# Gate and up weights with two neighbouring features per partition

### What does this kernel compute?

```python
h = x + mixer_gmlp(rmsnorm(x, norm_mix_g), ...)
y = rmsnorm(h, norm_ffn_g)
probs = softmax(y @ router_w)              # 16 experts, each token takes 2
for each expert e, for its tokens xb:      # rows of y
    hid = silu(xb @ w_gate[e]) * (xb @ w_up[e])    # (n, 2048) @ (2048, 1024)
    yb = hid @ w_down[e]                           # (n, 1024) @ (1024, 2048)
out = rmsnorm(h + sum of weight * yb, final_g)
```

### What was edited?

A gate or up unit now holds on partition p the features 256m + 2p and 256m + 2p + 1, one run of 8 KB in memory. Everything that meets these features follows the new order: the transposes of the gathered rows and of the residual take every other column, the router's weights and the gain of the second norm are loaded in that order, the gain by a load of its own (in runs of two floats) in place of its rows in the first transposed block.

```diff
-        gate_v = w_gate[0].rearrange("e (k p) c -> p e k c", p=P)
-        up_v = w_up[0].rearrange("e (k p) c -> p e k c", p=P)
+        gate_v = w_gate[0].rearrange("e (m p s) c -> p e m (s c)", p=P, s=2)
+        up_v = w_up[0].rearrange("e (m p s) c -> p e m (s c)", p=P, s=2)
...
-            sp.dma_start(vec_raw[KD:2 * KD, :], norm_ffn_g[0].rearrange("(k p) -> k p", p=P)).then_inc(vecs_loaded, 16)
...
+                if p == 2:
+                    sp.dma_start(ffn_gain[:, :].rearrange("p (m s) -> p m s", s=2),
+                                 norm_ffn_g[0].rearrange("(m p s) -> p m s", p=P, s=2)).then_inc(router_loaded, 16)
...
-                    src = w[:, expert, 2 * m:2 * m + 2, :]
-                    dst = dst.rearrange("p (k c) -> p k c", k=2)
-                    if not isinstance(expert, int):
-                        dst = dst.unsqueeze(1)
+                    src = w[:, expert, m, :]
...
-                    act.dma_start(rw[:, :, :], router_w.rearrange("(k p) e -> p k e", p=P)).then_inc(router_loaded, 16)
+                    act.dma_start(rw[:, :, :].rearrange("p (m s) e -> p m (s e)", s=2),
+                                  router_w.rearrange("(m p s) e -> p m (s e)", p=P, s=2)).then_inc(router_loaded, 16)
...
-                gain = vec_cols[:, KD + 8 * g:KD + 8 * g + 8].rearrange("p (h s) -> p s h", h=2)
+                gain = ffn_gain[:, 8 * g:8 * g + 8].rearrange("p (h s) -> p s h", h=2)
...
+            def every_other(cols, s):
+
+                return cols.rearrange("p (n s) -> p s n", s=2)[:, s, :]
+
+            def transpose_h2_pair(dst, g):
+
+                for s in range(2):
+                    for b in range(NB):
+                        last = T.transpose(dst[:, s * SEQ + b * P:s * SEQ + (b + 1) * P],
+                                           every_other(x[:, b, g * SEQ:(g + 1) * SEQ], s), ident[:, :])
...
-                    last = T.transpose(bank[6 + jj][:, g * P:(g + 1) * P], x_row[:, g * P:(g + 1) * P], ident[:, :])
+                    pair = x_row[:, g // 2 * SEQ:(g // 2 + 1) * SEQ]
+                    last = T.transpose(bank[6 + jj][:, g * P:(g + 1) * P], every_other(pair, g % 2), ident[:, :])
```

More of the change, by code:

```diff
@@ L65, in hybrid_trunk_kernel @@
         ident = sb("ident", [P, P])
-        vec_cols = sb("vec_cols", [P, 2 * KD + HEADS])
+        vec_cols = sb("vec_cols", [P, KD + HEADS])
+        ffn_gain = sb("ffn_gain", [P, KD])
         rw = sb("rw", [P, KD, E])
@@ L89, in hybrid_trunk_kernel @@
         xg_t = scratch[:, 1024:2048].rearrange("p (b k n) -> p b k n", b=2, k=2)
-        vec_raw = scratch[0:2 * KD + HEADS, 2048:2176]
+        vec_raw = scratch[0:KD + HEADS, 2048:2176]
         mix.close()
@@ L261, in _ @@
             sp.dma_start(vec_raw[0:KD, :], norm_mix_g[0].rearrange("(k p) -> k p", p=P)).then_inc(vecs_loaded, 16)
-            sp.dma_start(vec_raw[KD:2 * KD, :], norm_ffn_g[0].rearrange("(k p) -> k p", p=P)).then_inc(vecs_loaded, 16)
-            sp.dma_start(vec_raw[2 * KD:2 * KD + HEADS, :], a_b_s[0]).then_inc(vecs_loaded, 16)
+            sp.dma_start(vec_raw[KD:KD + HEADS, :], a_b_s[0]).then_inc(vecs_loaded, 16)
             def load_x(c):
@@ L296, in load_unit @@
                     m, w = unit // 2, (gate_v, up_v)[unit % 2]
-                    src = w[:, expert, 2 * m:2 * m + 2, :]
-                    dst = dst.rearrange("p (k c) -> p k c", k=2)
-                    if not isinstance(expert, int):
-                        dst = dst.unsqueeze(1)
+                    src = w[:, expert, m, :]
                 else:
                     src = down_v[:, expert, unit - 2 * PIECE_UNITS, :]
-                    if not isinstance(expert, int):
-                        dst = dst.unsqueeze(1)
+                if not isinstance(expert, int):
+                    dst = dst.unsqueeze(1)
                 sp.dma_start(dst, src).then_inc(unit_loaded[slot_of(unit)], 16)
@@ L406, in _ @@
             act.wait_ge(vecs_transposed, 1)
-            nc.scalar.copy(vec_cols[:, :], bank[0][:, 0:2 * KD + HEADS]).then_inc(vecs_ready, 1)
+            nc.scalar.copy(vec_cols[:, :], bank[0][:, 0:KD + HEADS]).then_inc(vecs_ready, 1)
             for g in range(KD // 2):
@@ L616, in gate_head @@
                     last = V.scalar_tensor_tensor(out=u[:, b, cols], in0=bank[h % 4][:, b * HD:(b + 1) * HD],
-                                                  scalar=vec_cols[:, 2 * KD + h:2 * KD + h + 1],
+                                                  scalar=vec_cols[:, KD + h:KD + h + 1],
                                                   in1=u[:, b, cols], op0=ALU.add, op1=ALU.mult)
@@ L668, in _ @@
             dve.wait_ge(consts_ready, 1)
-            dve.wait_ge(router_loaded, 32)
+            dve.wait_ge(router_loaded, 48)
             V.tensor_tensor(rwg[:, :, 0:E], rw[:, :, :],
-                            vec_cols[:, KD:2 * KD].unsqueeze(2).to_broadcast([P, KD, E]), ALU.mult)\
+                            ffn_gain[:, :].unsqueeze(2).to_broadcast([P, KD, E]), ALU.mult)\
              .then_inc(rwg_ready, 1)
@@ L864, in keep_warm @@
                     T.matmul(bank[bank_no][:, 0:P], ident[:, :], ident[:, :], start=True, stop=True)
-            pe.wait_ge(vecs_loaded, 48)
-            rows = 2 * KD + HEADS
+            pe.wait_ge(vecs_loaded, 32)
+            rows = KD + HEADS
             T.transpose(bank[0][:, 0:rows], vec_raw, ident[0:rows, 0:rows]).then_inc(vecs_transposed, 1)
@@ L876, in transpose_pair @@
                                            src[:, b, k * P:(k + 1) * P], ident[:, :])
+                return last
+            def every_other(cols, s):
[5 more added lines that the diff above has]
+                                           every_other(x[:, b, g * SEQ:(g + 1) * SEQ], s), ident[:, :])
                 return last
@@ L971, in _ @@
                     for g in range(4):
-                        transpose_pair(bank[4 + g], x, g).then_inc(h2_transposed, 1)
+                        transpose_h2_pair(bank[4 + g], g).then_inc(h2_transposed, 1)
             final_set = SET_OF[PIECES_IN + 1]
@@ L986, in _ @@
                     pe.wait_ge(h2_ready, 6 + g)
-                transpose_pair(bank[4 + g], x, 4 + g).then_inc(h2_transposed, 1)
+                transpose_h2_pair(bank[4 + g], 4 + g).then_inc(h2_transposed, 1)
             pe.wait_ge(h2_ready, 8)
```

### What did one profiled run look like?

The page is one execution under the profiler, slowest core; times in us unless marked ns, Lnnn a source line. Parts: engine busy times, 40 slices in busy tenths (PEclk is TensorE's granted clock), DMA queues, the critical chain, the costliest instruction groups (busy, mean ns, idle before and its releaser), DMA issues.

```text
span 1276.1 us, 13384 instructions
## 1 busy us (share of the span) xinstructions
PE 1167.8 (92%) x5217; PEld 545.5 (43%) x5217; DVE 390.5 (31%) x589; ACT 155.5 (12%) x231; POOL 6.4 (1%) x26
## 2 busy tenths in 40 slices
PE   7699999999999999999988898999898899989886
PEld 5488888887333333333333233333233333333322
DVE  4577788776402121021112020211202020211123
ACT  1032001012110110101011010101010101010002
POOL 0000000000000000000000000000000000000000
PEclk9799999999999999999999999999999999999998
DMA  9655554596899999999999999999999999999995
GB/s 336 229 183 196 198 181 149 183 350 264 351 368 417 359 421 413 419 415 417 417 416 418 414 420 412 422 410 423 409 423 411 422 412 420 415 418 416 416 418 246
DMA packets 106709, 460.28 MB, mean 361 GB/s; under 512 B 9368, under 2 KB 10944, under 8 KB 90048
## 3 DMA queue, kind: packets, MB, share of 16 engines
q1 hardware_dynamic: 103296, 458.28, 90.6%
q10 hardware_dynamic: 3392, 1.71, 0.5%
HBM read 457.86 MB, written 2.10 MB: 360 GB/s over the span
## 4 chain that ended last, share of the span: by engine, by line
PE 76%; DMA 16%; DVE 3%; ACT 2%; ACTq 2%; issue 1%; SPq 0%; DVEq 0%
PE bank L1064 26%; PE bank L1105 17%; DMA ring<-in_moe_w_up 14%; PE bank L889 7%; PE bank L891 7%; PE bank L890 7%; PE bank L1040 6%; PE bank L1020 3%; ACTq L417 2%; DMA more_slots<-in_moe_w_up 1%; PE bank L1093 1%; DVE sil L821 1%; DVE sil L819 1%; ACT sil L506 1%; ACT sil L509 1%
## 5 line engine op out<-in xcount | busy, mean ns | idle before, releaser
L1064 PE MATMUL bank<-ring,xg 128*64 128x512 f32 x1664 | 402.9, 595 | 38.5 <-DMA ring<-in_moe_w_up 38.5
L1064 PEld LDWEIGHTS bank<-ring,xg 128*64 128x64 f32 x1664 | 126.3, 137 | 275.5 <-issue 241.1
L889 PE MATMUL bank<-w_hi,act_hi 128*128 128x512 f32 x384 | 153.8, 400 | 13.2 <-DVE w_lo L572 12.3
L891 PE MATMUL bank<-w_hi,act_lo 128*128 128x512 f32 x384 | 151.6, 395 | 0.0
L890 PE MATMUL bank<-w_lo,act_hi 128*128 128x512 f32 x384 | 151.4, 394 | 0.0
L1105 PE MATMUL bank<-ring,sil 128*64 128x512 f32 x640 | 140.0, 592 | 0.0
L793 DVE TENSOR_TENSOR acc<-acc,bank 128x512 f32<-128x512 f32 x136 | 85.8, 682 | 144.4 <-PE bank L1040 143.7
L572 DVE TENSOR_TENSOR w_lo<-ring,w_hi 128x1024 fp32r<-128x1024 f32 x96 | 117.7, 1226 | 3.3
L1064 PE MATMUL bank<-more_slots,xg 128*64 128x512 f32 x384 | 112.7, 592 | 1.1 <-DMA more_slots<-in_moe_w_up 1.1
L803 DVE COPY x_row<-bank 128x512 f32<-128x512 f32 x16 | 11.1, 691 | 308.5 <-PE bank L1020 307.4
L1040 PE MATMUL bank<-y,back 64*128 64x512 f32 x272 | 93.9, 635 | 0.0
(11 more groups left out here) (160 smaller groups left out, 470.9 us busy)
## 6 DMA issues: line engine op xcount, KB each, us to landing
ring<-in_moe_w_gate SPq DMA_DIRECT2D x112, 1024.0 KB, 18.3
ring<-in_moe_w_up SPq DMA_DIRECT2D x96, 1024.0 KB, 18.4
ring<-in_moe_w_down SPq DMA_DIRECT2D x80, 1024.0 KB, 20.2
more_slots<-in_moe_w_up SPq DMA_DIRECT2D x32, 1024.0 KB, 18.2
more_slots<-in_moe_w_down SPq DMA_DIRECT2D x32, 1024.0 KB, 17.6
ring<-in_a_w_in SPq DMA_DIRECT2D x31, 1024.0 KB, 5.3
ring<-in_a_w_out SPq DMA_DIRECT2D x16, 1024.0 KB, 5.4
more_slots<-in_moe_w_gate SPq DMA_DIRECT2D x16, 1024.0 KB, 17.9
```

The lines of the kernel that those rows point to most:

```text
L889: T.matmul(dst, hi, wh, start=(k == 0), stop=False)
L891: last = T.matmul(dst, lo, wh, start=False, stop=(k == KD - 1))
L1064: ins = T.matmul(bank[c][at:at + TOK, :], xg[:, 2 * m + s, :], slot(slot_of(2 * m + up))[:, s * F + c * BANK:s * F + (c + 1) * BANK], star ...
```

### How fast was the old version?

| what | value |
|---|---|
| time, median of 3 runs | 1279.2 us (1278.59 to 1279.28) |
| time of the profiled execution | 1276.1 us (its span; no other time of it is given) |
| PE busy | 1167.8 us (92%) |
| chain that ended last | PE 76%, DMA 16% (up units 14% + 1%) |
| products of gate and up, L1064 | 402.9 us + 112.7 us busy |
| products of down, L1105 | 140.0 us + 70.1 us busy |
| DMA read from HBM | 457.86 MB, 360 GB/s over the span |
| gate unit, from issue to landing | 18.3 us |
| router weights (128 KB), from issue to landing | 24.9 us |

### What happened to the run time?

The edit saved 1.6% of the run time.

The changed kernel takes 1259.34 us, the median of four runs (1257.75 to 1261.97), against 1279.24 us of the kernel before (1278.59 to 1279.92). The ratio is 0.9842, with a 95% interval of 0.9830 to 0.9854: 19.9 us less. The profiled execution after has a span of 1259.9 us; it was the longest of the four (1261.97 us), so the spans of the two profiles differ by 16.2 us only.

A forecast was written before the change was run, and what follows sets the result against it. The weight stream was taken to bound the expert loop, TensorE close behind. Longer gate and up runs would save 1.6 us a round, 21.5 us over 13.6 rounds, nearly all reaching the end: 1257.5 us, range 1249 to 1268.

The forecast's parts named there:

- the weight stream bounds the rounds: Expert loop: each round reads 24 units of 1 MB in 60.4 us at 417 GB/s; TensorE could run one in 56.4.
- the packet size sets the rate: Gate and up loads: 8 KB packets move at 426 GB/s, 4 KB packets at 410, as read in one trace.
- The size of that term: Expert loop: gate and up take 39.4 us in place of 40.9, 1.6 us a round, 21.5 us over 13.6 rounds.
- the 426 GB/s of the down stretch: Rate read where the loop's packets are 8 KB, taken as what gate and up would reach with 8 KB runs.
- its way to the other side: 426 GB/s belongs to the down stretch, stream stays at 410, gain's runs delay mixer weights some 4 us: 1283 us; slower 0.04.
- the rest of the change weighs little: Outside the weight stream: what is added, transposes and the gain's load, is small; one small load leaves the start.
- the load that was dropped: Start of the kernel: one small load leaves; no size given.
- the gain's new 8-byte runs: Second norm's gain, loaded in the mixer, where the DMA moves only about 200 GB/s: counted as small.
- the transposes of every other column would stay inside TensorE's slack: Gathered rows in the expert loop: even at twice their time, transposes fit the 4 us a round TensorE waits.

### Why the prediction came out right, with two errors that cancelled

The change made the kernel faster by 19.9 us, and the main cause is the longer run of the gate and up weights. Put alone into the kernel before, it took 1265.3 us (1280.5 beside it); taken alone out of the changed kernel, it left 1274.0 us. Sixteen of the 24 MB of each round now move in 8 KB packets, the stream rises from 417 to 424 GB/s, and a round that the stream bounds takes 59.36 us in place of 60.42. Over the 13.6 rounds that fit in 410 to 1230 us, in which the stream runs with hardly a gap, that makes 14.4 us: a product and not a reading, but putting the long runs in gave 15.2 us and taking them out cost 14.6. The other 5.5 us come from the start: the loop over the experts begins that much earlier, mainly because ScalarE stands for a shorter time at the issue of a small load. In the two profiled executions, only 16.2 us apart, 5.5 us lie ahead of the loop and 10.7 in it; in the one after, TensorE lost 1.7 us at 414 to 417 us, where the granted clock was 0.50 (1.2 GHz) behind a short wait for the activation; in the one before it was 1.00 there.

- That the weight stream bounds the rounds, with TensorE close behind, was right for the loop from about 650 us on. TensorE's waits for up units in 700 to 1180 us shrank from 32.0 to 21.2 us and did not vanish, so the stream is still what ends last. From the loop's start to 650 us TensorE waited for no unit in either trace: its rounds took about 55 us, on units that had been loaded ahead. The faster stream counts there too, since from about 430 us on it runs without a pause, but it shows only later, when the units loaded ahead are used up.
- That the packet size sets the rate was right. With all weights in 4 KB runs the loop moved 413 GB/s and the kernel took 1286.7 us; with all in 8 KB runs it moved 424. Holding fewer units under way (gate units landing after 20.9 us in place of 23.6) left it at 424, and the down units, in 8 KB runs both times, moved at 428 GB/s before and 427 after, though more was under way after.
- The size of that term was off: 1.6 us a round was forecast, 1.06 was measured, 14.4 us in all in place of 21.5. (The two times that the forecast subtracted, 40.9 and 39.4 us, differ by 1.5, which would make some 20.9 us.) The step that failed is the use of the 426 GB/s of the down stretch as the rate that gate and up would have. The two stretches that were compared differ in packet size and in the part of the round: with 4 KB packets throughout, the part that carries down moves 416 GB/s and the part that carries gate and up 411; with 8 KB throughout, 427 and 423. Like for like, gate and up go from 411 to 423: 16.78 MB take 40.8 us and then 39.7, 1.2 us less, near the measured 1.06. The forecast had this as its way to the other side, that the 426 GB/s belong to the down stretch; of the 16 GB/s that it read between the two stretches, 4 to 5 do. What slows the stream in that part was not tried.
- That the rest of the change weighs little was wrong: a gain at the start was missed. The forecast named the load that was dropped, and looked at the gain's new 8-byte runs, but passed over the router's weights, whose runs double from 64 to 128 B. ScalarE issues these and then the 8 KB of the router's bias, and stood at the issue of the bias for 20.05 us before and 14.57 after; the cast behind it held up TensorE for 12.3 us and then for 7.2. The first product of the loop came at 311.98 us in place of 317.50, of which some 0.9 us are due to what comes ahead of the router's loads. That the longer runs are what shortened the stop is likely, but no run changed the router's load alone. With the bias load moved to the other queue in the kernel before, and nothing else changed, ScalarE did not stop there at all and the kernel took 1265.3 us, 15.2 less than before.
- That the transposes of every other column would stay inside TensorE's slack held: their weight loads rose from a median of 141 to 208 ns each, eight in a round, about 0.5 us, where TensorE waits some 2.7 us a round for the stream even now. The gain's 8-byte runs held nothing up that the trace shows.

So 21.5 us forecast from one source became about 14.4 from it and 5.5 from another, and 1257.5 us stood close to 1259.3 for a reason that is only in part the one given. That the two errors nearly cancelled is luck.

The Trainium skill, "DMA: Bandwidth & Descriptors", section "Bandwidth", gives 425 GB/s for a 16 MB load by one core whose neighbour is idle. The Trainium skill, same page, "Where 436 GB/s comes from", says that for transfers between HBM and SBUF the memory side binds at about 358, a figure that the section "Bandwidth" gives for both cores of a pair streaming. The trace of this one core agrees with the first figure, 424, and lies above the second. The Trainium skill, same page, section on the iDMA fabric, has 408.7 GB/s for one core's stream of 1 MiB loads in 4 KiB rows; here it is 413 with nothing but such rows, and the measurement decides.

### What carries over to other kernels?

In a stream-bound loop the run per partition is worth a look even at 4 KB: here 8 KB gave 2.7% more rate (413 to 424 GB/s), for a new order of features that costs the rest of the kernel next to nothing. Two rates read from one trace are comparable only if they come from the same part of the loop: the part alone made 4 to 5 GB/s here, a quarter or more of the 16 that were read as the effect of the run. And every load whose pattern a change touches is worth a line in the sum, above all one with thousands of short runs ahead of a compute engine's other work: here the time was seen at a later issue of that engine, and not at the load itself.

### What did the runs show of the hardware that was not expected?

- The issue of a small load can hold a compute engine for long: ScalarE stood 20.05 us at one behind a load of 2048 runs of 64 B, and 14.57 us behind one of 1024 runs of 128 B with the same bytes (two other loads stood ahead on the same queue both times). The engine's own instructions waited meanwhile.
- The wait that followed also cost clock: after 12.3 us of standing idle TensorE's granted clock was 0.50 (1.2 GHz), and its next twelve products took some 2.4 us more than at full clock.
- What a packet costs beyond its bytes, an estimate: one of 16 DMA engines moves 4 KB in 158.7 ns at 413 GB/s and 8 KB in 309.1 ns at 424, so twice the first less the second, about 8 ns, is the price of one packet more.
- The stream's rate varies by about 1% with the part of the round (416 and 411 GB/s, 427 and 423), with the packets all alike. Why was not found.
- With 8 KB runs the up units were longer under way, 23.6 us from issue to landing in place of 18.4, at a higher rate: an estimated 10.0 MB under way in place of 7.7 (landing time by rate). With gate and up put back to 4 KB the time was 18.4 us again.
